# Score banks in rotation and values per query tile, for the last head and the last pairs of a three-layer kernel

## The diff under test

In head 7 the six banks 4, 5, 6, 7, 0 and 1 are used as three pairs: map number 2 qt + cc goes to pair (2 qt + cc) % 3. Banks 0 and 1 belong to the projections, which are over; their first use in the rotation waits for the last three entries of `use`, later ones for the exponent three maps back. Values are multiplied per query tile, 128 columns at a time, into bank 2: tile qt - 1 behind the first part of tile qt's transposes, tile 3 at the end. In pairs 7 and 15 the scores' banks alternate by query tile between 4, 5 and 0, 1, the first use of 0, 1 again waits for the last uses of the projection's banks, and values go per tile into bank 6: tiles 0 to 2 behind the finish of z = 3, 5 and 7, tile 3 at the end. VectorE's and ScalarE's orders stay as they are; they read other banks.

```diff
+    def score_banks(h, qt, cc):
+        return (4, 6, 0)[(2 * qt + cc) % 3 if h == 7 else cc]
+    def scored(self, h, qt, cc):
+        a = self.score_banks(h, qt, cc)
+        return self.K.psum[:, a:a + 2, :].rearrange("p a n -> p (a n)")[:, 0:768]
...
             for cc in range(2):
-                if z:
+                if h == 7 and 2 * qt + cc == 2:
+                    for use in self.use[-3:]:
+                        e.wait_ge(*use)
+                elif h == 7 and 2 * qt + cc > 2:
+                    e.wait_ge(s.sm_exp, 2 * z + cc - 2)
+                elif z:
                     e.wait_ge(s.sm_exp, 2 * z - 1 + cc)
+                out = self.scored(h, qt, cc)
...
+        def values(qt):
+            z = 4 * h + qt
+            e.wait_ge(s.tr_a, z + 1)
+            e.wait_ge(s.tr_v, z + 1)
+            e.wait_ge(s.tok_c, 2 * h + 2)
+            out = psum[:, 2, 128 * qt:128 * qt + 128]
+            for n in range(6):
+                m = e.matmul(out, v[:, n, :], self.aT[b][:, n, 128 * qt:128 * qt + 128], start=n == 0, stop=n == 5)
+            if qt == 3:
+                m.then_inc(s.pv_mm, 1)
...
             turn(qt, 0, 4)
+            if h == 7 and qt:
+                values(qt - 1)
             yield
         turn(3, 4, 6)
         yield
+        if h == 7:
+            values(3)
+            yield
+            return
...
-        e.activation(self.x2[:, h, :], psum[:, 3, :], ACT.Copy).then_inc(s.pv_c, 1)
+        e.activation(self.x2[:, h, :], psum[:, 2 if h == 7 else 3, :], ACT.Copy).then_inc(s.pv_c, 1)
...
+    def score_bank(P, z):
+        return (0 if P % 8 == 7 and z // 2 % 2 else 4) + z % 2
...
-            if i:
+            if P % 8 == 7 and z == 2:
+                for use in self.use[self.use0[P] + 4:self.use0[P] + 7]:
+                    e.wait_ge(*use)
+            elif P % 8 == 7 and z:
+                e.wait_ge(s.sm_exp, o["sm_exp"] + i - 2)
+            elif i:
...
             m.then_inc(s.tr_mm, 1)
+            if P % 8 == 7 and z % 2 and z > 1:
+                last_values(z // 2 - 1)
+
+        def last_values(qt):
+            e.wait_ge(s.tr_a, o["tr_a"] + 4 * P + qt + 1)
+            e.wait_ge(s.tr_v, o["tr_v"] + 4 * P + qt + 1)
...
+            for y in range(2):
+                for j in range(2):
+                    m = e.matmul(psum[64 * j:64 * j + 64, 6, 128 * qt:128 * qt + 128], v[:, y, 64 * j:64 * j + 64],
+                                 self.aT[(2 * P + j) % 3][:, y, 128 * qt:128 * qt + 128], start=y == 0, stop=y == 1,
+                                 skip_group_check=True)
...
         def values():
+            if P % 8 == 7:
+                last_values(3)
+                return
```

More of the change, by code:

```diff
@@ L2465, in pool_project @@
         yield
+    @staticmethod
+    def score_banks(h, qt, cc):
[3 more added lines that the diff above has]
+        return self.K.psum[:, a:a + 2, :].rearrange("p a n -> p (a n)")[:, 0:768]
     def pe_attend(self, e, h):
@@ L2475, in scores @@
             for cc in range(2):
-                if z:
+                if h == 7 and 2 * qt + cc == 2:
[4 more added lines that the diff above has]
+                elif z:
                     e.wait_ge(s.sm_exp, 2 * z - 1 + cc)
+                out = self.scored(h, qt, cc)
                 for a0, a1 in ((0, 512), (512, 768)):
-                    m = e.matmul(psum[:, 4 + 2 * cc + a0 // 512, 0:a1 - a0],
-                                 q[64 * cc:64 * cc + 64, 128 * qt:128 * qt + 128], k[64 * cc:64 * cc + 64, a0:a1],
-                                 start=True, stop=True)
+                    m = e.matmul(out[:, a0:a1], q[64 * cc:64 * cc + 64, 128 * qt:128 * qt + 128],
+                                 k[64 * cc:64 * cc + 64, a0:a1], start=True, stop=True)
                 m.then_inc(s.sc_mm, 1)
+        def values(qt):
[8 more added lines that the diff above has]
+                m.then_inc(s.pv_mm, 1)
         def turn(qt, n0, n1):
@@ L2538, in scores @@
                 e.wait_ge(s.sm_neg, 2 * z + cc + 1)
-                e.activation(self.p[cc][z % 3][:, :],
-                             psum[:, 4 + 2 * cc:6 + 2 * cc, :].rearrange("p a n -> p (a n)")[:, 0:768], ACT.Exp,
+                e.activation(self.p[cc][z % 3][:, :], self.scored(h, qt, cc), ACT.Exp,
                              scale=self.rq[b][:, 2 * qt + cc:2 * qt + cc + 1], bias=st[:, cc:cc + 1], accum_out=st[:, 2 + cc:3 + cc]).then_inc(s.sm_exp, 1)
@@ L2577, in scores @@
                 e.wait_ge(s.sc_mm, 2 * z + cc + 1)
-                e.reduce_max(st[:, cc:cc + 1],
-                             psum[:, 4 + 2 * cc:6 + 2 * cc, :].rearrange("p a n -> p (a n)")[:, 0:768],
-                             AX.X).then_inc(s.sm_max, 1)
+                e.reduce_max(st[:, cc:cc + 1], self.scored(h, qt, cc), AX.X).then_inc(s.sm_max, 1)
                 e.wait_ge(s.sm_max, 2 * z + cc + 1)
@@ L3032, in scores @@
             for j in range(2):
-                e.matmul(psum[:, 4 + j, 0:n], q[64 * j:64 * j + 64, 128 * qt:128 * qt + 128],
+                e.matmul(psum[:, self.score_bank(P, z + j), 0:n], q[64 * j:64 * j + 64, 128 * qt:128 * qt + 128],
                          k[64 * j:64 * j + 64, 0:n], start=True, stop=True).then_inc(s.sc_mm, 1)
@@ L3044, in finish @@
             m.then_inc(s.tr_mm, 1)
+            if P % 8 == 7 and z % 2 and z > 1:
[3 more added lines that the diff above has]
+            e.wait_ge(s.tr_v, o["tr_v"] + 4 * P + qt + 1)
+            if qt == 0:
+                e.wait_ge(s.tok_c, o["tok_c"] + P + 1)
+                e.wait_ge(s.at_y, o["at_y"] + P)
+            for y in range(2):
[3 more added lines that the diff above has]
+                                 skip_group_check=True)
+            if qt == 3:
+                m.then_inc(s.pv_mm, 1)
         def values():
+            if P % 8 == 7:
+                last_values(3)
+                return
             e.wait_ge(s.tr_a, o["tr_a"] + 4 * P + 4)
@@ L3073, in exponent @@
                 e.wait_ge(s.tr_mm, o["tr_mm"] + i - 3)
-            e.activation(pp[:, 0:n], pp[:, 0:n] if self.kind(P) < 2 else psum[:, 4 + i % 2, 0:n], ACT.Exp,
+            e.activation(pp[:, 0:n], pp[:, 0:n] if self.kind(P) < 2 else psum[:, self.score_bank(P, z), 0:n], ACT.Exp,
                          scale=0.125 if self.kind(P) == 1 else self.rq[b][:, z:z + 1], bias=st[:, 1:2], accum_out=st[:, 2:3]).then_inc(s.sm_exp, 1)
@@ L3106, in maximum @@
             else:
-                e.reduce_max(st[:, 0:1], psum[:, 4 + i % 2, 0:n], AX.X).then_inc(s.sm_max, 1)
+                e.reduce_max(st[:, 0:1], psum[:, self.score_bank(P, z), 0:n], AX.X).then_inc(s.sm_max, 1)
             e.wait_ge(s.sm_max, o["sm_max"] + i + 1)
```

## The computation

```python
def diff_attention_blocks(q, k_all, v_all, lam):      # 8 heads, 512 queries, 768 keys
    def block(q_blk):                                 # 128 queries
        s = jnp.einsum("bqhcd,bkhcd->bchqk", q_blk, k_all).astype(jnp.float32) * scale
        p = jax.nn.softmax(s, axis=-1)                # c: two maps for each head
        attn = p[:, 0] - lam * p[:, 1]
        return jnp.einsum("bhqk,bkhe->bqhe", attn.astype(v_all.dtype), v_all)
...
def diff_finish(o, g, subln, lam_init, w_out):
    y = rms_norm(o, subln, SUBLN_EPS) * (1.0 - lam_init)
    return (y.reshape(B, T, DA_VW) * jax.nn.silu(g)) @ w_out
...
def memory_attention(q, k, v):                        # 4 heads of a hybrid layer, 256 keys
    s = jnp.einsum('bhqd,bhkd->bhqk', q, k).astype(jnp.float32) * (HEAD_DIM ** -0.5)
    p = jax.nn.softmax(s, axis=-1).astype(v.dtype)
    return jnp.einsum('bhqk,bhkd->bhqd', p, v)
...
    y = jnp.concatenate([oa * jax.nn.silu(a_g), ob * jax.nn.silu(b_g), om * jax.nn.silu(m_g)], axis=-1)
    return x + jnp.einsum('bte,ed->btd', y, w_out)
```

## Baseline

| | us |
|---|---|
| median of 3 runs | 2402.14 (2395.63 to 2405.61) |
| the profiled execution | 2402.53 |
| its span on the core | 2400.7 |
| TensorE busy | 2063.0 (86%) |
| VectorE busy | 1297.2 (54%) |
| ScalarE busy | 1118.0 (47%) |
| GpSimd busy | 709.6 (30%) |
| share of the chain that ended last: TensorE, VectorE, ScalarE | 56%, 19%, 12% |
| mean granted TensorE clock | 0.957 |

### Its profile

One profiled execution on the slowest core, in us unless ns is written; L12 is line 12 of the kernel. 1 busy time (PEld: TensorE's weight loads), 2 busy tenths in 40 slices (PEclk: granted clock), 3 DMA queues, 4 the chain that ended last, 5 costly groups with the idle time before them and its releaser, 6 DMA issues.

```text
span 2400.7 us, 56703 instructions
## 1 busy us (share of the span) xinstructions
PE 2063.0 (86%) x24540; PEld 1579.3 (66%) x24540; DVE 1297.2 (54%) x2181; ACT 1118.0 (47%) x1861; POOL 709.6 (30%) x417
## 2 busy tenths in 40 slices
PE   6999998788788888878799999979898879899878
PEld 4877776577666667656676666636566656666656
DVE  3288787634334444433456666652566652566752
ACT  5476676333333433332444554533455543455552
POOL 2244444100022130242332223223443323433433
PEclk9999999899989999998899999979999999999998
DMA  7233646733333223132131111103222212222212
GB/s 297 88 123 119 185 129 188 192 94 83 112 102 80 73 74 82 45 146 87 65 94 53 45 58 53 49 9 123 75 66 79 71 45 80 74 75 71 71 62 70
DMA packets 162200, 221.33 MB, mean 92 GB/s; under 512 B 84480, under 2 KB 116224, under 8 KB 161184
## 3 DMA queue, kind: packets, MB, share of 16 engines
q1 hardware_dynamic: 151808, 177.99, 24.2%
q0 software_dynamic: 8992, 36.57, 5.0%
q10 hardware_dynamic: 1152, 3.15, 0.3%
HBM read 164.98 MB, written 42.21 MB: 86 GB/s over the span
## 4 chain that ended last, share of the span: by engine, by line
PE 56%; DVE 19%; ACT 12%; issue 9%; POOL 3%; DMA 1%; ACTq 0%; DVEq 0%; POOLq 0%; SPq 0%
PE ps L267 8%; PE ps L269 7%; PE ps L268 7%; PE ps L1578 3%; PE ps L1568 2%; PE ps L1600 2%; DVE Y L1741 2%; PE ps L2519 2%; PE ps L394 2%; PE ps L3056 2%; PE ps L2479 1%; PE ps L3033 1%; ACT DE L1698 1%; ACT p L2539 1%; DVE s L977 1%
## 5 line engine op out<-in xcount | busy, mean ns | idle before, releaser
L252 POOL TENSOR_TENSOR wbl<-wb,wbh 128x1024 fp32r<-128x1024 f32 x128 | 309.5, 2418 | 638.6 <-ACT wbh L247 638.4
L267 PE MATMUL ps<-hT2h,wbh 128*128 128x512 f32 x416 | 180.1, 433 | 13.2 <-POOL wbl L252 12.9
L1741 DVE COPY_PREDICATED Y<-rc,ps 128x512 f32<-128x512 int32 x120 | 85.4, 731 | 195.8 <-ACT DE L1698 134.4
L267 PE MATMUL ps<-hTh,wah 128*128 128x512 f32 (+1 forms) x512 | 180.1, 352 | 11.0 <-POOL wal L252 11.0
L268 PE MATMUL ps<-hTl,wah 128*128 128x512 f32 (+1 forms) x512 | 174.5, 341 | 0.0
L269 PE MATMUL ps<-hTh,wal 128*128 128x512 f32 (+1 forms) x512 | 174.4, 341 | 0.0
L267 PE MATMUL ps<-hT1h,wbh 128*128 128x512 f32 (+1 forms) x432 | 168.8, 391 | 3.1 <-POOL hT1l L2660 3.1
L247 ACT ACTIVATE wbh<-wb 128x1024 fp32r<-128x1024 f32 x128 | 134.6, 1052 | 68.7 <-PE ps L2198 43.4
L269 PE MATMUL ps<-hT2h,wbl 128*128 128x512 f32 x416 | 164.5, 395 | 0.0
L268 PE MATMUL ps<-hT2l,wbh 128*128 128x512 f32 x416 | 163.9, 394 | 0.0
L1915 POOL TENSOR_TENSOR ro<-ro 128x768 f32<-128x768 f32 x6 | 10.9, 1815 | 496.2 <-DVE ro L338 496.2
(11 more groups left out here) (422 smaller groups left out, 5332.3 us busy)
## 6 DMA issues: line engine op xcount, KB each, us to landing
wb<-in_w_in SPq DMA_DIRECT2D x56, 512.0 KB, 3.5
wm<-in_ada SPq DMA_DIRECT2D x48, 512.0 KB, 5.8
s_str_dram<-s POOLq DMA_DIRECT2D x42, 576.0 KB, 8.7
bkv<-s_str_dram SPq DMA_DIRECT2D x96, 192.0 KB, 3.3
wa<-in_rw_in SPq DMA_DIRECT2D x34, 512.0 KB, 3.8
wb<-in_da_in SPq DMA_DIRECT2D x32, 512.0 KB, 3.5
ARI<-s_str_dram SPq DMA_DIRECT2D x96, 128.0 KB, 3.5
wb<-in_w_out SPq DMA_DIRECT2D x16, 512.0 KB, 3.5
```

The lines of the kernel that those rows point to most:

```text
L252: e.tensor_tensor(self.lo[:, n % 2], self.raw[:, n % 3], self.hi[:, n % 2].bitcast(F32), ALU.subtract).then_inc(self.K.s.w_lo, 1)
L267: e.matmul(z, wh[:, k, :], hi[:, k, a:b], start=k == 0, stop=False)
L1741: e.copy_predicated(self.Y[:, l - 1], twice(self.mY[l - 1]), banks[:, :, 0:256]).then_inc(v, 1)
```

## Timing with the edit

The kernel now needs 0.6% less time.

The changed kernel took 2388.31 us, the median of 8 runs, beside 2401.2 for the kernel before in the same comparison (8 runs): ratio 0.994, 95% interval 0.9925 to 0.9954. That is 12.9 us, with an interval from 11.0 to 18.0, where 12.3 were forecast, and the median lies 1.7 us under the forecast time of 2390. The profiled execution has a span of 2388.6 us, for 2400.7.

What follows compares the result with a forecast made beforehand. One long chain through TensorE bounds the kernel, with three stretches where one head is alone. Gains of 4.0 (head 7), 4.7 (pair 7) and 3.6 (pair 15) sum to 12.3 us, giving 2390 us, range 2382 to 2397.

Steps and rivals of the forecast that it cites:

- Rotation in head 7: Head 7's scores on three bank pairs: VectorE's backlog covers the edit, so 0 us gained.
- Values per tile in head 7: Head 7's product cut into four pieces: 4.0 us gained, between 1.3 and 6.2 depending on the clock.
- Second bank pair in the pairs: Pairs 7 and 15: VectorE no longer waits for scores, last tile's maxima 3.23 us earlier in each.
- Values per tile in the pairs: Pairs 7 and 15, low clock: 2.76 us saved at the end, 1.34 added to the path; 4.7 per pair with rotation.
- The full clock's 6.45: Pairs 7 and 15: gain of each at 2.4 GHz, all pieces hidden but the last, 6.45 us.
- 1.1 us lost behind pair 15: Output's products behind pair 15 start at half speed: 1.1 us lost, leaving 3.6 gained.
- The lower bound, 0: Behind pair 15: the least that half speed could cost, 0 us; the upper bound was 1.8.
- the half speed behind pair 7: Behind pair 7: next products at half speed lie beside a DMA of 4.77 us, so the 4.7 gained pass on.
- The second bank pair brings nothing: Rival, pairs 7 and 15: exponents, not scores, hold VectorE; only 5.8 us gained, 2396 us; chance 0.12.
- Hidden by another wait: Rival: another wait (weights, the DMA) ends last behind the stretches, or new waits hold scores; 2398 to 2402 us; chance 0.10.
- Weight loads exposed: Rival, the pieces in all three stretches: four times as many weight loads make the kernel slower, 2419 us; chance 0.08.
- The clock back early in all three stretches: Rival, head 7 and pairs 7 and 15: denser TensorE work brings the clock back early, 2383 to 2386 us; chance 0.12.

Runs made afterwards that it cites:

- after: The kernel with the whole change, against the kernel before: median 2388.31 us, ratio 0.9925 to 0.9954.
- the repeat: The changed kernel run once more, unchanged, against the kernel before: median 2388.66 us, ratio 0.9932 to 0.9967.
- the first execution: The changed kernel as first profiled, against the kernel before: span 2388.6 us for 2400.7.

## Afterwards

### Why the prediction was right, point by point

- **Rotation in head 7: 0.** Right, and for the reason given. Tile 2's maximum stands 14.41 to 14.44 us behind the begin with and without it. That nothing moves because tile 3's scores stand behind waiting transposes is shown by moving them.
- **Values per tile in head 7: 4.0, between 1.3 and 6.2.** The mechanism was right; the size was 5.87 in one execution and 4.45 in the other. A piece took 1.50 to 1.58 at the full clock, for 1.35, and 2.77 at the low one, for 2.7. The step that was too simple: I let the clock rise once, behind the second or the third piece. It rose at the end of the first, or ahead of it, and fell again. No single value is right for this term; the two executions of after and the two kernels with the same pieces but the old banks (38.34, 36.71) put it at 4.2 to 5.9.
- **Second bank pair in the pairs: 3.23 each.** 3.18 and 3.45 alone, period 2.41 to 2.42 as worked out from VectorE's own steps.
- **Values per tile in the pairs: 1.42 on top, 4.7 in all.** At the low clock to the end the pairs gained 4.56 and 4.22. The full clock's 6.45 was seen as 6.58 once the clock was held.
- **1.1 us lost behind pair 15: wrong for this execution.** Timeline of after, the last pieces and the first records of the product behind them (to the earlier trace rows):

```profile
2339.59 1.98 PE L3094 MATMUL ps<-aTc,vc 128*64 128x128 f32 x16
...
2341.50 0.58 PE L267 MATMUL ps<-yT2h,wbh 128*128 128x512 f32 x1
...
2341.91 0.39 PE L268 MATMUL ps<-yT2l,wbh 128*128 128x512 f32 x1
```

The first record took 0.58 us, the next 0.39, and the part behind the pair 46.96 for 46.87. The clock rose within the first record (1.00 from 2341.69 on), although it had been at 0.50 through all pieces. The lower bound, 0, was right here and in the repeat (46.98), but it hangs on where the rise falls: in the run with head 7's values alone, whose pairs are those of before, the clock stayed at 0.50 for 1.50 us behind pair 15's gate product, and that part took 47.59. What I had set at nothing, the half speed behind pair 7, cost 1.41 in one execution and nothing in the other. I had it beside the DMA; it fell on the sums that follow the DMA (2.49 us for six records in the chain above).
- **The rivals.** The second bank pair brings nothing: false, the pairs' rotation alone gives 3.2 and 3.5. Hidden by another wait: false, both DMAs keep their distance. Weight loads exposed: a record of a piece costs (1.50 - 1.35) / 12 = 0.01 us more than its columns, far from the 0.13 at which the change would have lost. The clock back early in all three stretches: not so. It was up earlier than forecast in head 7 in both executions, at the end of pair 7 in one, and at 0.50 through pair 15's pieces in both; held by force it gives pairs of 13.76.

The sum came out at 14.2 for 12.3, in two ways. That the medians differ by 12.9, so near the forecast, is luck: their interval reaches from 11.0 to 18.0 us, and in the first execution terms that were too small (head 7, the pairs) stand beside one that was missing (behind pair 7). In the first execution head 7 gave 1.9 more than its term, pair 7 1.1 and pair 15 0.6, and 1.7 were lost between the stretches; in the repeat head 7 gave 0.45 more, pair 7 0.1 less, pair 15 0.6 more, and 0.9 came in between.

### To carry to other kernels

More banks help where an engine waits for what is written into them, and only as far as the order of instructions lets the writer go ahead: look at the idle time ahead of the reader, and at what stands in front of the writer in its queue. A long product at the end of a softmax can be cut by tiles and put into the gaps between transposes if its pieces fit them; a gap is worth its length at the clock that will run there. Where an edit is worth some 0.5%, compare stages between marks in the trace, and more than one execution, since whole times here spread by 0.3 to 0.6% with the same code.

### What the runs showed that I had not expected

- One and the same kernel runs its stages at different clocks from execution to execution: head 7's stage 36.63 and 38.05, pair 7's 14.56 and 15.78. What a stage wins by an early rise, the next wait can lose. The Trainium skill, "TensorE: Matmul & The Clock Gate", Part 1, says of a kernel's slow matmuls at its start that their number is "run-variable"; these rows show the like in the middle of one.
- In pair 7 of the repeat TensorE was busy 9.18 of 9.90 us with scores, transposes and pieces, at 0.50 throughout; with products that nobody reads in the waits, pair 7's whole stage ran at 1.00, busy 12.10 of 13.75.
- A product of two float32 operands with 512 columns takes 0.44 us for each of its two records at the full clock (7.03 us for 16); the projections' records of 512 columns, whose operands are rounded parts, begin 0.23 apart (1565.96 and 1566.19 in the kernel before).
